# Every other weight panel is issued by ScalarE on its own DMA queue

### Which function is being tuned?

```python
for i in range(DEPTH):                       # first stack: attention, mLSTM, HGRN2, attention
    u = rmsnorm(h, norm_gain[i])
    y = branch(u @ w_in) @ w_out             # w_in: 1024 x 2560 (a), 1024 x 8208 (b), 1024 x 4096 (c)
    h = h + y
for i in range(DEPTH_2):                     # second stack
    z = rmsnorm_2(x, norm_g[i]) @ w_in[i]    # split into three branches and a merge gate
    up = jnp.einsum('bsnw,nwd->bsnd', branches, w_up[i])
    x = x + jnp.sum(gates * up, axis=2) @ w_out[i]
    x = x + (p[i] @ w_ple[i]) * jax.nn.sigmoid(rmsnorm_2(x, ple_norm_g[i]) @ w_ple_gate[i])
```

### What does the change do?

Odd panels from the third on are no longer issued by SyncE, unless the panel that held the slot before is a whole one. ScalarE issues such a panel t when its program opens panel t-2: it waits there for the low cut of panel t-2, issues the transfer or transfers, and goes on to the high cut of panel t-1. SyncE issues the others under the waits that it had. The semaphore values of all panels are now counted ahead of the programs.

```diff
+        for p in panels:
+            for k in range(len(p.moves(raw(p)))):
+                weights_in[p.at % NSLOT].mark("panel", p.at, k)
+
+        def by_scalar(p):
+
+            return p.at >= NSLOT and p.at % 2 and not panels[p.at - NSLOT].whole
+
+        def transfer(do, p):
+            for k, (dst, src) in enumerate(p.moves(raw(p))):
+                do.dma_start(dst, src).then_inc(weights_in[p.at % NSLOT].sem, 16)
...
             for t in range(NSLOT, len(panels)):
-                load(t)
+                if not by_scalar(panels[t]):
+                    load(t)
...
             def opened(p):
                 if p.at == 0:
                     cut_hi(0)
+                if p.at + NSLOT < len(panels) and by_scalar(panels[p.at + NSLOT]):
+                    act.wait_ge(lo_cut, p.at)
+                    transfer(do, panels[p.at + NSLOT])
                 if p.at + 1 < len(panels):
                     cut_hi(p.at + 1)
```

More of the change, by code:

```diff
@@ L294, in build @@
             signal(x) for x in ("times_cos", "prob_scaled", "conv_gated", "gpsimd_ready"))
-        signals = [*weights_in, tokens_in, rows_in, small_in, select_in, cmp_w1_in, stored, projected, norm_summed, head_summed,
+        signals = [tokens_in, rows_in, small_in, select_in, cmp_w1_in, stored, projected, norm_summed, head_summed,
                    rotated, scored, turned, valued, spread, gate_turned, decay_spread, decay_mapped, decay_summed,
@@ L818, in load @@
             def load(t):
-                p = panels[t]
                 if t >= NSLOT:
@@ L825, in load @@
                         sp.wait_ge(lo_cut, old.at)
-                for k, (dst, src) in enumerate(p.moves(raw(p))):
-                    do.dma_start(dst, src).then_inc(*weights_in[t % NSLOT].mark("panel", t, k))
+                transfer(do, panels[t])
             do.dma_start(xin, io["x"].rearrange("o (a p) d -> p (o a) d", p=P)).then_inc(*tokens_in.mark("x"))
```

### Where does the old version spend its time?

The page is one execution under the profiler, slowest core; times in us unless marked ns, Lnnn a source line. Parts: engine busy times, 40 slices in busy tenths (PEclk is TensorE's granted clock), DMA queues, the critical chain, the costliest instruction groups (busy, mean ns, idle before and its releaser), DMA issues.

```text
span 1927.2 us, 30758 instructions
## 1 busy us (share of the span) xinstructions
PE 1775.4 (92%) x12772; PEld 1629.6 (85%) x12772; DVE 1157.7 (60%) x1963; ACT 876.5 (45%) x1609; POOL 234.6 (12%) x191
## 2 busy tenths in 40 slices
PE   5989989999997898899999999999888999999977
PEld 4977889888897896797799999898777999989876
DVE  3773673566667764467643667766553466766753
ACT  3654453455457232546531325565343133565444
POOL 0121030122200110002100201120000110121000
PEclk9996999999998997799996989999998799999989
DMA  5421787656453221162272534433337253443431
GB/s 150 132 66 27 123 129 128 106 104 102 129 167 115 66 67 66 52 145 88 66 164 67 126 90 132 132 109 127 108 115 151 78 117 115 127 123 102 149 115 66
DMA packets 253924, 209.25 MB, mean 109 GB/s; under 512 B 68590, under 2 KB 246465, under 8 KB 253658
## 3 DMA queue, kind: packets, MB, share of 16 engines
q1 hardware_dynamic: 244838, 202.89, 40.5%
q10 hardware_dynamic: 8948, 4.40, 1.5%
HBM read 206.23 MB, written 1.05 MB: 108 GB/s over the span
## 4 chain that ended last, share of the span: by engine, by line
PE 72%; DVE 10%; ACT 9%; issue 4%; DMA 4%; POOL 1%; ACTq 0%; DVEq 0%; POOLq 0%
PE psum L858 69%; ACT weights_hi L1263 4%; DVE weights_lo L1673 3%; DMA weights<-in_b_w_in 3%; PE psum L990 2%; ACT normed_hi L1352 1%; ACT squares L1350 1%; POOL squares L2468 1%; DMA weights<-in_w_in 1%; DVE normed_lo L1840 0%; DVE neg_max L2005 0%; ACT arena_rounded L1404 0%; DVE residual L1820 0%; ACTq L1645 0%; DVE arena L1851 0%
## 5 line engine op out<-in xcount | busy, mean ns | idle before, releaser
L858 PE MATMUL psum<-normed_hi,weights_hi 128*128 128x256 f32 (+1 forms) x2032 | 618.0, 304 | 44.4 <-DVE weights_lo L1673 29.5
L858 PE MATMUL psum<-normed_lo,weights_hi 128*128 128x256 f32 (+1 forms) x2032 | 595.5, 293 | 0.0
L858 PE MATMUL psum<-normed_hi,weights_lo 128*128 128x256 f32 (+1 forms) x2032 | 593.6, 292 | 0.0
L1673 DVE TENSOR_TENSOR weights_lo<-weights,weights_hi 128x2048 fp32r<-128x2048 f32 (+4 forms) x195 | 437.3, 2243 | 196.9 <-ACT weights_hi L1263 196.5
L858 PEld LDWEIGHTS psum<-normed_hi,weights_hi 128*128 128x128 f32 x2032 | 401.4, 198 | 61.9 <-issue 57.3
L1263 ACT CAST weights_hi<-weights 128x2048 fp32r<-128x2048 f32 (+4 forms) x195 | 357.4, 1833 | 208.6 <-PE psum L858 153.0
L858 PEld LDWEIGHTS psum<-normed_lo,weights_hi 128*128 128x128 f32 x2032 | 402.1, 198 | 1.7
L858 PEld LDWEIGHTS psum<-normed_hi,weights_lo 128*128 128x128 f32 x2032 | 402.0, 198 | 0.0
L858 PE MATMUL psum<-arena 128*64 128x128 f32 (+14 forms) x2096 | 328.0, 321 | 17.3 <-issue 7.6
L858 PEld LDWEIGHTS psum<-arena 64*128 64x128 f32 (+8 forms) x2096 | 242.7, 186 | 89.1 <-issue 57.6
L858 PE MATMUL psum<-arena_rounded,weights_hi 128*128 128x256 f32 (+1 forms) x1280 | 255.0, 299 | 25.4 <-DVE arena_rounded L1984 12.1
(11 more groups left out here) (249 smaller groups left out, 1902.4 us busy)
## 6 DMA issues: line engine op xcount, KB each, us to landing
weights<-in_w_in SPq DMA_DIRECT2D x60, 1024.0 KB, 5.4
weights<-in_b_w_in SPq DMA_DIRECT2D x32, 1024.0 KB, 10.1
weights<-in_c_w_in SPq DMA_DIRECT2D x16, 1024.0 KB, 5.5
weights<-in_a_w_in SPq DMA_DIRECT2D x12, 1024.0 KB, 5.2
weights<-in_w_up SPq DMA_DIRECT2D x12, 1024.0 KB, 5.0
weights<-in_a_w_in SPq DMA_DIRECT2D x32, 256.0 KB, 4.6
weights<-in_a_w_out SPq DMA_DIRECT2D x8, 1024.0 KB, 5.2
weights<-in_b_w_out SPq DMA_DIRECT2D x8, 1024.0 KB, 5.4
```

What stands on the lines that cost most here:

```text
L858: return do.matmul(out, lhsT, rhs, start=start, stop=stop, skip_group_check=True)
L1673: do.tensor_tensor(lo(p), raw(p), hi(p).bitcast(F32), ALU.subtract).then_inc(*lo_cut.mark(t))
```

### How fast was the old version?

| | before |
|---|---|
| median of three runs | 1928.09 us |
| profiled execution | 1928.97 us, span 1927.2 us, mean granted clock 0.926 |
| PE busy | 1775.4 us (92%) |
| DVE busy | 1157.7 us (60%) |
| ACT busy | 876.5 us (45%) |
| chain that ended last | PE 72%, DVE 10%, ACT 9%, issue 4%, DMA 4% |
| high cut on ACT, 195 times | 357.4 us busy, 208.6 us idle before it, 153.0 of that until PE |
| low cut on DVE, 195 times | 437.3 us busy, 196.9 us idle before it, 196.5 of that until the high cut |
| panels of in_b_w_in, 32 of 1 MB | median 10.1 us from issue to landing |
| panels of in_w_in, 60 of 1 MB | median 5.4 us from issue to landing |

### What happened to the run time?

Slower: a run takes 1.0% more time than it did.

The changed kernel takes 1949.87 us (median of four runs, 1943.2 to 1953.72) against 1930.02 us for the kernel before on the same chips: a ratio of 1.0103, with a 95% interval of 1.0064 to 1.0143. The profiled execution took 1947.19 us, its span 1945.4 us, and its mean granted clock was 0.924 (before 0.926).

What follows compares the result with a forecast made beforehand. The prediction took TensorE to bound the kernel (busy 92% of the span), weights only in short stretches. Late starts, 8 us, plus 6 us for panels of four transfers and thinner slack gave +14 us: 1941 us, range 1922 to 1968.

Steps and rivals of the forecast that it cites:

- a load can't start earlier on ScalarE, only later: Every other load starts later, when ScalarE reaches the place; between 200 and 287 us, 0.9 us after the slot was free.
- the late start costs some 8 us on the chain: About 200 to 287 us, loads of in_b_w_in: about 1.3 us for each of some six transfers, 8 us in all.
- panels of several transfers are dear to issue: Some eight panels of four transfers (in_a_w_in) each delay a high cut 2 us or more; 6 us including thinner slack.
- thinner slack: Second stack: loads have less slack there; put at 6 us together with eight or so panels of four transfers.
- most of the issues fall into idle time: Whole kernel: most of 97 or so issues, 36 us of ScalarE, fall into its 208.6 us idle before high cuts.
- two queues might share the DMA engines better and win back some 13 us: in_b_w_in: overlapping transfers save a third of 52 us, ending at about 1915 us; chance of faster by over 0.5%: 0.15.

### Why was the prediction right on the time, and where its sum was not?

**The change made the kernel slower, by 1.03% (1930.02 to 1949.87 us), as forecast (1941 us, 1922 to 1968).** The main cause is a load that ScalarE issued right behind 2 MB of other transfers. (The high cut is ScalarE's rounded copy of a weight panel, the low cut is VectorE's subtraction behind it, which frees the panel's slot; TensorE needs both.) At the start of the second stack ScalarE issues two transfers of compression weights and then, by the change, the three transfers of one narrow weight panel; these three issues took 11.2 us (5.54, 2.87 and 2.76), in which ScalarE could make no high cut, and VectorE and TensorE ran dry (14.45 us of idle time before the next low cut). With this one panel given back to SyncE the kernel took 1941.47 us, 1.0038 of before and not 1.0103: 12.5 us of the loss (13.7 by the profiled executions). With the compression weights moved behind it, the same three issues took 1.7 us. The second cause is the late start of loads in the mLSTM layer. With only that layer's odd panels on ScalarE the kernel took 1.0023 of before (1.0003 to 1.0042), 4.4 us by the totals and 8.2 by the profiled execution up to a mark within HGRN2. With all other odd panels on ScalarE and these two parts left to SyncE, it was 1.0007 (0.9977 to 1.0038), no loss that the totals resolve; the profiled execution shows 2.3 us of it, in the second attention layer.

**That a load can't start earlier on ScalarE, only later: right.** SyncE issued within 0.01 us of the slot's coming free. A kernel that left every transfer on SyncE's queue but let odd ones start only when ScalarE reached its place took 1.0083 of before (1.0058 to 1.0108), and in the stretch that holds the mLSTM layer it lost 14.6 us, at least as much as the change (7.6). With the high cut moved ahead of the wait and the issue that stretch still lost 13.9 us. So there the late start costs, and the second queue isn't needed for the loss.

**That the late start costs some 8 us on the chain: right in size, wrong in place.** The prediction counted 1.3 us on each of six transfers between 200 and 287 us, 8 us in all, where the chain before ran through loads. That stretch lost 2.5 us. Another 3.5 us came behind it, in 224 us in which TensorE had never paused, and which the prediction therefore took as safe. (The last 1.5 of the 7.6 us are a run of 400 products behind that at a lower clock, so the agreement with 8 is partly luck.) In the 224 us one pair of loads of in_b_w_in took 26 us to land, before as after, 13 us each, while low cuts followed one another every 8.8 us (from 292.00 to 362.43 us before). There a start 4.4 us late is passed on to the load behind it: the even panel issued at 356.78 us, right behind its low cut, landed 21.11 us later, where before it took 15.2. An engine busy without a break says that the slack is not negative. It doesn't say how large it is. The slack had to be read from the waits of the high cuts: before, 5 of them in that stretch already waited for the load, 8.6 us in all. After, 9 did, for 30.3 us.

**That panels of several transfers are dear to issue: right for the panels of four, and far too small for what it left out.** I put 6 us on some eight of them, each holding up a high cut by 2 us or more, and on thinner slack. In the first attention layer the four transfers of one such panel took ScalarE 2.99 us in all and cost nothing. In the second attention layer two of them put 2.21 and 2.36 us of idle time before high cuts that had had none, as forecast, and up to the end of that layer 2.5 us were lost; with the high cut placed ahead of the issues it lost nothing. The 12.5 us are one panel of three transfers, for what stood ahead of it. No term of the prediction had that. The diff showed that ScalarE already issued the compression weights, and the page showed that these take 10.5 and 16.1 us to land. Which odd panel would come next on that queue could have been read off.

**That most of the issues fall into idle time: right.** The other 79 panels, 29 us of ScalarE even at 0.37 us each, cost no more than the 2.5 us above.

**That two queues might share the DMA engines better and win back some 13 us: it didn't come.** The landing times were 10.7 and 10.2 us for the two queues where one queue had 10.1, and the mean rate was 108 GB/s where it was 109. The 13 us were also reckoned too high: a third of 52 us less 8 us is 9 us, which ends at 1919 us and not at 1915.

**What luck did.** The sum of 14 us lies near the measured 20, but its parts don't match. In the profiled execution the narrow panel's stretch lost 16.4 us, for which the sum had no term; the losses that it did name, put at 8 and 6 us, measured 6.1 and 2.5; and 8.9 us came back in the second stack (5.5 and 3.4), which it hadn't either. That these two omissions went against each other was luck.

**What came back.** TensorE's clock took another course in the second stack. The first 154 products took 25.02 us at a mean granted clock of 0.73 (a mean between the levels 1.2 and 2.4 GHz, in shares of the upper) where they had taken 21.82 at 0.84; then 262 products took 42.02 us at 0.73 where they had taken 45.89 at 0.67. Up to these 262 the second stack had lost 16.4 us, and 5.5 us came back within the next 105. The stop of 11 us isn't the reason: with this panel and those of the mLSTM layer left to SyncE there was no stop, and the same stretch was 6.4 us shorter than before, with the 262 products in 41.10 us at 0.75. In the second layer of that stack the kernel after was 3.4 us faster than before, nearly all in 154 products that took 23.53 us and not 26.45, at a clock of 0.79 and not 0.70. The kernel with only the mLSTM panels on ScalarE, whose transfers there are issued as before, shows the same step (23.51 us), but then took 44.30 us at 0.69 for 262 products that had taken 41.12, and ended the layer no faster. The three kernels that issue this layer's odd panels as the change does were all 3.3 to 3.4 us faster there. So whether these gains belong to the change or to chance is open; what makes the clock take one course or the other wasn't tried.

**What stays open.** The four profiled kernels with the mLSTM part as in the change lost between 3.9 and 11.2 us up to the same products, one execution each, so the second cause is known only to a few microseconds; the totals say 4.4 with an interval of 0.6 to 8. How much outstanding traffic makes an issue slow, and whether its bytes or its short rows do it, was not measured. And with the high cut placed ahead of the wait and the issue the kernel took 1944.49 us, 1.0065, which refutes that the issue in front of the cuts was the cost in the mLSTM layer (it lost 13.9 us there), but this order was only 3 us dearer than the other (5 by the ratios) and not the 14 us or more that I had expected. The 2.5 us that it wins back in the second attention layer are a part of the answer.

### What carries over to other kernels?

A transfer should be issued by an engine whose program reaches the place as soon as the buffer is free; an in-order engine with evictions to do starts it behind them, and where loads fill most of the time between two uses, each late start is handed on to the next load, even under a TensorE that shows no gap. An engine that computes should issue nothing right behind large transfers of short rows, on whichever queue these are: the issue takes long on either engine, but only there does work stand still for it. Before transfers move to another engine, look at what of the moved work comes right behind such traffic: here one panel of 96 made more than half of the loss. Where issues of several transfers must stand beside a step that others wait for, put that step first if the load has slack (that won 2.5 us here in one layer), and not where it has none. Spreading loads over two queues bought no bandwidth.

### What did the hardware show that I had not expected?

- The time of an issue depends on what is outstanding, and not only on the issuing engine's own queue. A transfer of 1 MB with nothing large in front took 0.37 us to issue. A transfer of the narrow panel behind 2 MB in rows of 512 B took 2.76 to 5.54 us, and the second of the two compression transfers itself took 1.75 us in the first layer and 4.58 in the second. SyncE, with nothing large on its own queue while ScalarE's queue had those 2 MB, took 7.22 us to issue one transfer of the narrow panel. The profile counts this time neither as busy nor as a wait for a semaphore: it appears as "issue" before the next instruction (13.04 us, the second compression transfer's issue included) and as a piece of the sequencer's queue in the chain.
- TensorE's mean granted clock over the same products differed between the profiled kernels, 0.67 or 0.73 over 262 of them and 0.70 or 0.79 over 154, which moves a layer by 3 to 4 us. A difference of a few microseconds between two profiled executions is therefore read only after the clock of that stretch.
